# Weight tiles of the turned stages placed 64 bytes further on, and two stages with another order of wide and narrow products

### What is the reference?

```python
def swiglu(x, w_gate_up, w_down):            # ffn00, ffn01, ffn10, ffn11
    gate, up = jnp.split(x @ w_gate_up, 2, axis=-1)
    return (jax.nn.silu(gate) * up) @ w_down
...
def _conv_ffn(h, w_up, conv_w, w_down):      # ffn2
    u = h @ w_up
...
    a, b = jnp.split(u, 2, axis=-1)
    return (jax.nn.silu(a) * b) @ w_down
```

### What was edited?

Each `raw` (and `low`) and each `high` buffer is 16 floats (64 bytes) longer, so that a buffer begins 4160 bytes after the one before it instead of 4096. In the turned groups the tile begins 64 bytes into its buffer, for the high part, the low part (with the raw tile) or both, as `places` says for each stage. In ffn10 the two wide and two narrow products of a column block alternate; in ffn11 every second column block has the narrow products before the wide ones, but for the first tile of a group. Number and shapes of instructions stay.

```diff
+HALF_LINE = 16
...
-        raw = [sb(f"raw{i}", [P, ROWS * GW]) for i in range(RAWS)]
-
-        low = [at(f"low{i}", [P, ROWS * GW], raw_at + i * ROWS * GW * 4, F32R) for i in range(RAWS)]
-        high = [sb(f"high{i}", [P, ROWS * GW], F32R) for i in range(HIGHS)]
+        raw = [sb(f"raw{i}", [P, ROWS * GW + HALF_LINE]) for i in range(RAWS)]
+
+        low = [at(f"low{i}", [P, ROWS * GW + HALF_LINE], raw_at + i * (ROWS * GW + HALF_LINE) * 4, F32R) for i in range(RAWS)]
+        high = [sb(f"high{i}", [P, ROWS * GW + HALF_LINE], F32R) for i in range(HIGHS)]
...
+        places = dict(ffn00_up=(HALF_LINE, 0), ffn01_up=(0, HALF_LINE), ffn10_up=(HALF_LINE, HALF_LINE), ffn11_up=(HALF_LINE, HALF_LINE),
+                      ffn2_up=(HALF_LINE, 0))
+
+        def places_of(t):
+            gi = tiles[t][0]
+            return places.get(groups[gi][0], (0, 0)) if gi in turned_nth else (0, 0)
+
+        def high_cols(t, a, b):
+            o = places_of(t)[0]
+            return high[t % HIGHS][:, o + a:o + b]
...
+        def low_cols(t, a, b):
+            o = places_of(t)[1]
+            return low[t % RAWS][:, o + a:o + b]
...
-            dst = raw[t % RAWS][:, 0:kn * n].rearrange("p (k n) -> p k n", k=kn)
+            dst = raw_cols(t, 0, kn * n).rearrange("p (k n) -> p k n", k=kn)
...
-                nc.scalar.activation(high[t % HIGHS][:, 0:n], raw[t % RAWS][:, 0:n], ACT.Copy).then_inc(high_ready, 1)
+                nc.scalar.activation(high_cols(t, 0, n), raw_cols(t, 0, n), ACT.Copy).then_inc(high_ready, 1)
...
+                    if stage == "ffn10_up":
+                        for kk in range(kn):
+                            from_high(kk, k0 + kk == 0)
+                            mm = from_low(kk, last and kk == kn - 1)
+                    elif stage == "ffn11_up" and c % 2 and k0:
+                        for kk in range(kn):
+                            from_low(kk, False)
+                        for kk in range(kn):
+                            mm = from_high(kk, False, last and kk == kn - 1)
+                    else:
+                        for kk in range(kn):
+                            from_high(kk, k0 + kk == 0)
+                        for kk in range(kn):
+                            mm = from_low(kk, last and kk == kn - 1)
```

More of the change, by code:

```diff
@@ L419, in wait_used, with raw_cols @@
                 eng.wait_ge(used, early[t + 1])
+        places = dict(ffn00_up=(HALF_LINE, 0), ffn01_up=(0, HALF_LINE), ffn10_up=(HALF_LINE, HALF_LINE), ffn11_up=(HALF_LINE, HALF_LINE),
[6 more added lines that the diff above has]
+            return high[t % HIGHS][:, o + a:o + b]
+        def raw_cols(t, a, b):
+            o = places_of(t)[1]
+            return raw[t % RAWS][:, o + a:o + b]
+        def low_cols(t, a, b):
+            o = places_of(t)[1]
+            return low[t % RAWS][:, o + a:o + b]
         def load(sp, t):
@@ L463, in low_to @@
                 dve.wait_ge(high_ready, t + 1)
-                nc.vector.tensor_tensor(low[t % RAWS][:, 0:n], raw[t % RAWS][:, 0:n],
-                                high[t % HIGHS][:, 0:n].bitcast(F32), ALU.subtract).then_inc(low_ready, 1)
+                nc.vector.tensor_tensor(low_cols(t, 0, n), raw_cols(t, 0, n),
+                                high_cols(t, 0, n).bitcast(F32), ALU.subtract).then_inc(low_ready, 1)
                 split["low"] += 1
@@ L487, in tile_products @@
                     before(k0 + kk, tb)
-                wh = high[t % HIGHS][:, kk * n:(kk + 1) * n]
-                wl = low[t % RAWS][:, kk * n:(kk + 1) * n]
+                wh = high_cols(t, kk * n, (kk + 1) * n)
+                wl = low_cols(t, kk * n, (kk + 1) * n)
                 a, b = (x(k0 + kk, tb) if callable(x) else x[:, k0 + kk, tb * P:(tb + 1) * P] for x in (xa, xb))
@@ L511, in turned_products @@
             k = groups[gi][4]
+            stage = groups[gi][0]
             for i, t in enumerate(tiles_of[gi]):
@@ L520, in turned_products, with from_high @@
                     o = two[c // 2][:, c % 2, :]
-                    for kk in range(kn):
-                        cols = slice(kk * GW + c * P, kk * GW + (c + 1) * P)
+                    def from_high(kk, start, stop=False):
+                        cols = kk * GW + c * P, kk * GW + (c + 1) * P
                         if whole:
[L524 to L531, removed]
+                            return nc.tensor.matmul(o, high_cols(t, *cols), xhl[:, k0 + kk, :, :].rearrange("p two t -> p (two t)"), start=start, stop=stop)
+                        nc.tensor.matmul(o[:, 0:SEQ], high_cols(t, *cols), xh[:, k0 + kk, :], start=start, stop=False)
@@ new lines, in from_high, with from_low @@
+                        return nc.tensor.matmul(o[:, 0:SEQ], high_cols(t, *cols), xl[:, k0 + kk, :], start=False, stop=False)
+                    def from_low(kk, stop):
+                        cols = kk * GW + c * P, kk * GW + (c + 1) * P
+                        return nc.tensor.matmul(o[:, 0:SEQ], low_cols(t, *cols), xh[:, k0 + kk, :], start=False, stop=stop)
+                    last = k0 + kn == k
+                    if stage == "ffn10_up":
[12 more added lines that the diff above has]
+                            mm = from_low(kk, last and kk == kn - 1)
@@ L532, in turned_products @@
+                    if last and c % 2:
                         mm.then_inc(acc_ready[c // 2], 1)
@@ L1436, in channel_rows_pe @@
                     for k in range(DC):
-                        wh = high[t % HIGHS][:, k * n:(k + 1) * n]
-                        wl = low[t % RAWS][:, k * n:(k + 1) * n]
+                        wh = high_cols(t, k * n, (k + 1) * n)
+                        wl = low_cols(t, k * n, (k + 1) * n)
                         a, b = (x[:, k, tb * P:(tb + 1) * P] for x in (xh, xl))
```

### What does the profiler show before the change?

How to read it: one execution, slowest core, us unless ns; L and a number is a source line. 1 busy time by engine, 2 the same in 40 slices (tenths; PEclk the granted TensorE clock), 3 DMA queues, 4 the chain that set the end, 5 groups by cost and what they waited for, 6 DMA issues and landing times.

```text
span 1607.3 us, 27808 instructions
## 1 busy us (share of the span) xinstructions
PE 1590.6 (99%) x11143; PEld 1348.8 (84%) x11143; DVE 1046.0 (65%) x1600; ACT 906.1 (56%) x1383; POOL 268.8 (17%) x233
## 2 busy tenths in 40 slices
PE   9999999999999999999999999999999999999999
PEld 7888888888888888887777888888887787799997
DVE  6665576766556664588766566655657855869873
ACT  6565455655546654596555456554557632566652
POOL 2221001122101220024031001220040200014320
PEclk9999999999999999999999999999999999999999
DMA  8665565666556666553222347666453312556552
GB/s 281 191 190 186 188 202 177 190 185 193 189 180 206 187 190 192 186 158 96 89 80 93 105 144 224 191 190 196 145 174 118 93 29 93 163 178 184 184 184 92
DMA packets 209250, 261.90 MB, mean 163 GB/s; under 512 B 21803, under 2 KB 145122, under 8 KB 209122
## 3 DMA queue, kind: packets, MB, share of 16 engines
q1 hardware_dynamic: 208834, 259.60, 51.7%
q10 hardware_dynamic: 288, 0.52, 0.1%
HBM read 259.01 MB, written 1.05 MB: 162 GB/s over the span
## 4 chain that ended last, share of the span: by engine, by line
PE 91%; DVE 5%; ACT 2%; issue 1%; DMA 0%; SPq 0%; POOL 0%; DVEq 0%; ACTq 0%
PE acc L491 14%; PE acc L493 13%; PE acc L492 13%; PE acc L524 9%; PE acc L530 6%; PE aux L524 5%; PE tr L524 5%; PE tr L530 3%; PE aux L530 3%; DVE low L464 1%; PE acc L527 1%; PE acc L526 1%; PE aux L491 1%; ACT high L454 1%; PE aux L493 1%
## 5 line engine op out<-in xcount | busy, mean ns | idle before, releaser
L464 DVE TENSOR_TENSOR low<-raw,high 128x1024 fp32r<-128x1024 f32 (+1 forms) x488 | 591.7, 1224 | 346.3 <-ACT high L454 345.5
L454 ACT ACTIVATE high<-raw 128x1024 fp32r<-128x1024 f32 (+1 forms) x488 | 507.8, 1049 | 336.4 <-PE acc L493 170.6
L524 PE MATMUL acc<-xhl,high 128*128 128x512 f32 x640 | 201.3, 396 | 0.0
L491 PE MATMUL acc<-high,xhl 128*128 128x512 f32 (+2 forms) x464 | 190.4, 410 | 1.3 <-DVE low L464 0.5
L491 PE MATMUL acc<-high,hh 128*128 128x512 f32 x472 | 184.9, 392 | 0.0
L493 PE MATMUL acc<-high,hl 128*128 128x512 f32 x472 | 183.8, 389 | 0.0
L492 PE MATMUL acc<-low,hh 128*128 128x512 f32 x472 | 183.7, 389 | 0.0
L493 PE MATMUL acc<-high,xhl 128*128 128x512 f32 (+2 forms) x464 | 178.7, 385 | 0.0
L492 PE MATMUL acc<-low,xhl 128*128 128x512 f32 (+2 forms) x464 | 177.9, 383 | 0.0
L530 PEld LDWEIGHTS acc<-xhl,low 128*128 128x128 f32 x800 | 145.2, 189 | 28.3
L530 PE MATMUL acc<-xhl,low 128*128 128x256 f32 x800 | 158.0, 279 | 0.0
(11 more groups left out here) (526 smaller groups left out, 2734.1 us busy)
## 6 DMA issues: line engine op xcount, KB each, us to landing
raw<-in_ffn_w_gate_up SPq DMA_DIRECT2D x350, 256.0 KB, 3.1
raw<-in_ffn_w_down SPq DMA_DIRECT2D x176, 256.0 KB, 3.0
raw<-in_gdn_w_in SPq DMA_DIRECT2D x96, 256.0 KB, 3.0
raw<-in_ffn_up SPq DMA_DIRECT2D x88, 256.0 KB, 3.1
raw<-in_w_in SPq DMA_DIRECT2D x72, 256.0 KB, 2.9
raw<-in_sc_w_in SPq DMA_DIRECT2D x48, 256.0 KB, 3.1
raw<-in_ffn_down SPq DMA_DIRECT2D x44, 256.0 KB, 2.9
raw<-in_gdn_w_out SPq DMA_DIRECT2D x32, 256.0 KB, 2.9
```

What stands on the lines that cost most here:

```text
L454: nc.scalar.activation(high[t % HIGHS][:, 0:n], raw[t % RAWS][:, 0:n], ACT.Copy).then_inc(high_ready, 1)
L464: nc.vector.tensor_tensor(low[t % RAWS][:, 0:n], raw[t % RAWS][:, 0:n], high[t % HIGHS][:, 0:n].bitcast(F32), ALU.subtract).then_inc(low_r ...
L491: nc.tensor.matmul(o, a, wh, start=(k0 + kk == 0), stop=False)
L524: nc.tensor.matmul(o, high[t % HIGHS][:, cols], xhl[:, k0 + kk, :, :].rearrange("p two t -> p (two t)"), start=(k0 + kk == 0), stop=False)
```

### How fast was the old version?

| | before |
|---|---|
| time, median of 2 runs | 1608.92 us (1608.76 to 1609.09) |
| profiled execution's span | 1607.3 us |
| TensorE busy | 1590.6 us, 99% |
| TensorE weight loads (they overlap the products) | 1348.8 us, 84% |
| VectorE busy | 1046.0 us, 65% |
| ScalarE busy | 906.1 us, 56% |
| share of TensorE in the chain that ended last | 91% |
| DMA, the weight queue's share of 16 engines | 51.7% |

### Did it help?

Slower: a run takes 0.57% more time than it did.

The kernel after takes 1618.51 us (1617.71 to 1619.32, two runs) against 1608.92 us before: slower by 0.57%, ratio 1.0057 with a 95% interval of 1.0038 to 1.0076. The profiled execution spans 1617.6 us, 10.3 us more than before.

What follows compares the result with a forecast made beforehand. The prediction took TensorE alone to bound the kernel, the other engines and DMA having slack. From 1608.9 us it took off about 2 us, part of a possible 5.8 us in wide turned products, giving 1607 us, range 1596 to 1616.

Steps and rivals of the forecast that it cites:

- TensorE alone sets the pace, the other engines and the DMA have slack: Turned groups: TensorE busy throughout at clock 1.00, VectorE and ScalarE little more than half, DMA 0.61, at worst 0.92.
- It can only alter how long one product holds TensorE, through the address of its weights or through its neighbours: Whole change: no instruction added or removed, so only a product's time on TensorE can move; no size given.
- A wide product of a turned group costs 4 to 5 ns more than the best for its width; that can be given back, in part, about 2 us: Turned groups: wide products 231 ns against 227; 1280 at 4.5 ns are 5.8 us, about 2 us expected back.
- the plain groups' 227 ns for a floor: Plain groups: twelve products of 512 columns in 2.72 us, 227 ns each, taken as the best for that width.
- The sum of 1607 us: Whole kernel: about 2 us off 1608.9, with no plain-group cost in the central forecast.
- half of the buffers would begin half a line off: Weight buffers at any stage: half begin half a line off, so only part of the 5.8 us gain was expected.
- The strongest way to slower: Plain groups too: weights off the line cost 4.5 ns on some 6,000 products, 27 us, about 1636 us; no separate chance.
- the time would stay within 2%: Whole kernel: chance 0.93 within 2%, 0.03 faster by over 2%, 0.04 slower by over 2%.

Runs made afterwards that it cites:

- the 128-byte kernels: Weight buffers 128 bytes longer than in the kernel before: alone 1618.36 us, with the change's places and orders 1617.57 us, with plain tiles 64 bytes in 1620.32 us.

### Why was the prediction wrong?

The main cause: the longer buffers moved the weight tiles against the activations that TensorE reads with them, in the plain groups (weights streamed past stationary activations) too. Before, all of them stood at the same address modulo 256 bytes, and products of 512 columns in the plain groups started every 227 ns; after, most tiles stand 64, 128 or 192 bytes off and the products start every 229 to 233 ns. The rest of the program, outside the five turned stages, grew by 10.1 us, from 1037.7 to 1047.8, of which 9.3 us lie in plain products that follow one another without a break. That is nearly all of the 10.3 us by which the two profiled executions differ (the medians differ by 9.6 us). With the longer buffers alone, no tile placed and no order changed, the kernel took 1618.25 us against 1609.41 us for the kernel before, run beside it. In the kernel before, 128 unused bytes ahead of the activations made it 1620.54 us, and 256 unused bytes 1609.16 us against 1608.96.

- "TensorE alone sets the pace, the other engines and the DMA have slack": right. After, TensorE is busy for 99% and has 91% of the chain as before, at a granted clock of 1.00. The median gate and up load lands in 3.3 us where it took 3.1. Even in the last microseconds, with no load, copy or subtraction of weights going on, plain products keep to 233 ns.
- "It can only alter how long one product holds TensorE, through the address of its weights or through its neighbours": right, and the address was it for the plain products.
- "A wide product of a turned group costs 4 to 5 ns more than the best for its width; that can be given back, in part, about 2 us": wrong. The wide products stayed at 232 to 234 ns; two narrow ones in a row went from about 115 to 118 ns each in the stages that keep that order. The first four turned stages lost 2.5 us in sum, ffn2 won 2.3 us, and together they came out 0.1 us from where they were. (By exact starts a wide product took 233 ns before, not 231.) The gain exists for one product but not for a block: with 128 unused bytes ahead of the activations the first of two wide products started 228.1 ns before the second where it had been 233.2, and its neighbours took it all back.
- The step that failed is the one that took the plain groups' 227 ns for a floor that would stay, and from which only a gain for the turned groups could be read. The sum of 1607 us thus put the change's cost in the plain groups at nothing; it was 9.3 us there. The 227 ns were no floor of the chip but a pace that hung on where the buffers stood to the activations. I did write that half of the buffers would begin half a line off "whatever the stage", and then used it to halve a gain in place of asking what it would do to the plain products.
- "The strongest way to slower is that weights off the line hold TensorE longer, in plain groups too, 4.5 ns on some 6,000 products, 27 us": the nearest to what happened, with the wrong cause and too large. The plain down products lost about 4 ns (227.0 to 231.1), but the kernel has only 3336 plain products of 512 columns, and the turned groups in sum lost nothing. And the line (a grid of 128 bytes) is not what counts: with buffers 128 bytes longer, every tile on that grid, the kernel took 1618.36 us.
- The range ended at 1616 us, 2.5 us short. It held a loss of 7 us, and the loss was 9.6. That the time would stay within 2% came true with the sign wrong, so it bears nothing out.

What stays open: why the difference modulo 256 sets the pace. A product streams one operand while the weight load for the next product reads another (in the kernel after, one product starts at 1607.08 us and the next one's load at 1607.09), and these two reads may be the pair that counts; no run here takes them apart. Nor did any run move weights and activations together by a distance that is no multiple of 256: that it is the difference of the two, and not a good place of its own for each, is the simplest reading and is not shown. Why the turned groups answer otherwise than the plain ones is open too. A kernel with the change's placing and buffers 256 bytes longer, which would keep the plain groups in step, was not tried: sixteen such buffers need 4096 bytes more in each partition, and for the 2048 of the 128-byte kernels another table had already been shortened.

### What carries over to other kernels?

Padding a buffer moves whatever lies behind it, in stages that nobody meant to touch: list the address of each operand of TensorE modulo 256 before and after, not only of the tile that is placed. Where TensorE is busy for 99%, read its pace from the distance between starts stage by stage; a steady 226 to 227 ns and a scatter of 226 to 236 look alike in the busy share and are 10 us apart here. A pace that is the best in one trace is not a floor: ask what holds it up before taking it for given.

### What did the runs show of the hardware that was not expected?

The pace of back-to-back plain products changed with the address of the streamed weights less that of the stationary activations, modulo 256 bytes. For 512 columns of weights streamed past a stationary 128 x 128 block of activations, the start distance was 227.6 ns at a difference of 0, 229.3 at 64, 232.8 at 128 and 233.5 at 192 (means over 88 to 176 tiles each). At 0 it is steady; at 128, in the down product of ffn00, it alternates between about 229 and 238 ns. Going there from a tile at 128 to one at 0, it took three products of 231 to 233 ns until the steady pace was back.

The Trainium skill, "SBUF — State Buffer", section "Who interferes with whom", gives TensorE two read ports, one for the moving operand and one for weight loads, and calls them independent. These runs don't bear out that the place of one operand is free of the other: moving the activations by 128 bytes took about 5 ns more per product (227.6 to 232.4), moving them by 256 nothing. Whether it is the ports, no run here shows. The Trainium skill, "TensorE: Matmul & The Clock Gate", section "Back-to-back issue gap", gives N / 2.4 + 2.5 ns for an isolated matmul at full clock; by it 512 columns take 215.8 ns, an estimate. Here, in float32 with a weight load per product and a granted clock of 1.00, the pace of plain products is 227 ns at best, and the measurement decides.

Narrow products of ffn2, weights stationary and 256 columns of activations streamed, go the other way: 120 ns each and steady at a difference of 0, 117.6 ns on average after the change, with a scatter of mostly 113 to 121. And where wide and narrow products of the turned groups follow one another, a difference of 128 made one of the two wide ones faster (228.1 ns for 233.2) and the other three slower, by 5 ns in sum. So the placing that is best for one kind of product is not best for the other; ffn2 took 116.1 us before, 113.8 after, and 114.9 with nothing but the gap of 128 bytes.
